# Row factors of two norms applied behind the gate product and the transposes, and output blocks transposed between gate blocks

## What was changed

`hT` becomes `xT` times the gain alone, and the first norm's row factor is applied to each gate block as it leaves PSUM (`gate_in`). The gate blocks use two banks in place of four; the first norm's sum stands behind gate block 0. `norm` of `eT` moves ahead of the expert loop. Behind the gate product each block gets the final gain (`xg`), is transposed right behind the next gate block (`rows_out`), and its square is added up on VectorE (`accy`); three products with a column of ones give the second norm's sums per token row. The factor is applied as the rows leave PSUM, three halves on ScalarE and three on VectorE, and the rows are stored in three pieces.

```diff
@@ -389,12 +389,19 @@
         dve_ch2, act_ch2 = sem("dve_ch2"), sem("act_ch2")
         X3 = [p + 4 * h for p in range(4) for h in range(2)]
         LAST = [bank[i] for i in (0, 5, 6, 7, 2, 3, 1, 4)]
+        GB = [bank[0], bank[5]]
+        OUT = [bank[i] for i in (7, 2, 3, 1, 4, 6)]
         X0 = [bank[i] for i in (1, 5, 0, 3)]
-        pe_end = Steps(sem("pe_end"), ["grms", "yrms"] + [f"out{i}" for i in range(6)])
+        pe_end = Steps(sem("pe_end"), ["grms", "yrms"])
         act_end = Steps(sem("act_end"), [f"sg{j}" for j in X3] + ["grs"]
-                        + ["sig0"] + [n for j in range(1, 8) for n in (f"sig{j}", f"sy{j - 1}")] + ["sy7", "yrs"])
-        dve_end = Steps(sem("dve_end"), [f"x3_{j}" for j in X3] + [f"hg{k}" for k in range(KC)] + [f"eN{k}" for k in range(KC)] + [f"x4_{j}" for j in range(8)]
-                        + [f"hy{k}" for k in range(KC)] + [f"out{i}" for i in range(6)])
+                        + ["sig0"] + [n for j in range(1, 8) for n in (f"sig{j}", f"sy{j - 1}")] + ["sy7", "yrt", "out0", "out2", "out4"])
+        dve_end = Steps(sem("dve_end"), [n for p in range(4) for n in (f"x3_{p}", f"x3_{p + 4}", f"hg{p}", f"hg{p + 4}")] + ["t0"]
+                        + [n for j in range(1, 8) for n in (f"t{j}", f"x4_{j - 1}", f"xg{j - 1}", f"acc{j - 2}") if n != "acc-1"]
+                        + ["x4_7", "xg7", "acc6", "acc7", "yrs", "out1", "out3", "out5"])
+        xg = ya
+        gt = [gl[:], Gs[:, 0:T]]
+        accy = back[0][:]
+        rsy = wAB[:, 0, :]
 
         w_in = a["w_in"][0].rearrange("(k p) c -> p k c", p=P)
         w1 = a["w1"].rearrange("l e (k p) f -> (l e) p k f", p=P)
@@ -582,10 +589,11 @@
                           orow[0:96, 8:10, :]).then_inc(d_out, 16)
             eng.dma_start(a["new_lru_h_p"].rearrange("l b (c x) -> (l b c) x", x=P), lrowo[0:8, :]).then_inc(d_out, 16)
             eng.dma_start(a["new_lru_h_s"].rearrange("l b (c x) -> (l b c) x", x=P), lrowo[8:72, :]).then_inc(d_out, 16)
-            sp_.wait_ge(dve_end.sem, dve_end.at("out5"))
-            eng.dma_start(a["y_prompt"][0].rearrange("(c p) d -> p c d", p=P), yrow[:, 0:2, :]).then_inc(d_out, 16)
-            eng.dma_start(a["y_sample"].rearrange("b t d -> (b t) d"), yrow[0:NS, 2, :]).then_inc(d_out, 16)
-            sp_.wait_ge(d_out, 16 * 8)
+            for c, dst in enumerate((a["y_prompt"][0, 0:P, :], a["y_prompt"][0, P:2 * P, :], a["y_sample"].rearrange("b t d -> (b t) d"))):
+                sp_.wait_ge(act_end.sem, act_end.at(f"out{2 * c}"))
+                sp_.wait_ge(dve_end.sem, dve_end.at(f"out{2 * c + 1}"))
+                eng.dma_start(dst, yrow[0:TOK[c][1], c, :]).then_inc(d_out, 16)
+            sp_.wait_ge(d_out, 16 * 9)
             sp_.wait_ge(state_out, 16 * 3 * G + 1)
 
 
@@ -865,26 +873,31 @@
             ch = Chain(act, act_ch2)
             for j in X3:
                 act.wait_ge(dve_end.sem, dve_end.at(f"x3_{j}"))
-                ch.step(act_f(sq[:, j, :], xT[:, j, :], ACT.Square), act_end, f"sg{j}")
+                ch.step(act_f(sq[:, j, :], xT[:, j, :], ACT.Square, scale=1.0 / 32), act_end, f"sg{j}")
+
             act.wait_ge(pe_end.sem, pe_end.at("grms"))
-            ch(act_f(rs, bP[0][:, 0:T], ACT.Ln, bias=EPS, scale=1.0 / D))
+            ch(act_f(rs, bank[6][:, 0:T], ACT.Ln, bias=EPS))
             ch.step(act_f(rs, rs, ACT.Exp, scale=-0.5), act_end, "grs")
 
             def square_x4(j):
                 act.wait_ge(dve_end.sem, dve_end.at(f"x4_{j}"))
-                ch.step(act_f(sq[:, j, :], xT[:, j, :], ACT.Square), act_end, f"sy{j}")
+                ch.step(act_f(sq[:, j, :], xT[:, j, :], ACT.Square, scale=1.0 / 32), act_end, f"sy{j}")
 
             for j in range(8):
-                act.wait_ge(gate_done, j + 1)
+                act.wait_ge(dve_end.sem, dve_end.at(f"t{j}"))
                 if j >= 2:
                     act.wait_ge(dve_end.sem, dve_end.at(f"x4_{j - 2}"))
-                ch.step(act_f(sg[j % 2], R4[j % 4][:, 0:T], ACT.Sigmoid), act_end, f"sig{j}")
+                ch.step(act_f(sg[j % 2], gt[j % 2], ACT.Sigmoid), act_end, f"sig{j}")
                 if j >= 1:
                     square_x4(j - 1)
             square_x4(7)
+            ch(act_f(gl[:, 0:1], ones[:, 0:1], ACT.Sqrt))
             act.wait_ge(pe_end.sem, pe_end.at("yrms"))
-            ch(act_f(rs, bP[1][:, 0:T], ACT.Ln, bias=EPS, scale=1.0 / D))
-            ch.step(act_f(rs, rs, ACT.Exp, scale=-0.5), act_end, "yrs")
+            ch(act_f(rsy[:, 0:2], bank[0][:, T:T + 2], ACT.Sqrt, bias=EPS))
+            ch.step(act_f(rsy[0:NS, 2:3], bank[0][0:NS, T + 2:T + 3], ACT.Sqrt, bias=EPS), act_end, "yrt")
+            act.wait_ge(dve_end.sem, dve_end.at("yrs"))
+            for c, (t0, n) in enumerate(TOK):
+                ch.step(act_f(yrow[0:n, c, 0:512], OUT[2 * c][0:n, :], ACT.Identity, scale=rsy[0:n, c:c + 1]), act_end, f"out{2 * c}")
 
 
         @block.vector
@@ -1240,6 +1253,9 @@
             ch(v.tensor_copy(rowid[:], cst[:, K_ROW:K_ROW + 1]))
             n_loops = dve.value_load(steps[0:1, NE + XSTEPS:NE + XSTEPS + 1], min_val=2, max_val=3)
             dve.sem_inc(cmb_done.sem, 4)
+            for k in range(KC):
+                ch(v.scalar_tensor_tensor(out=eT[:, k, :], in0=eT[:, k, :], scalar=par[:, C_GPLE + k:C_GPLE + k + 1],
+                                          in1=rs2, op0=ALU.mult, op1=ALU.mult))
             dve.wait_ge(act_mid.sem, act_mid.at("wrow"))
             dve.wait_ge(gathered.sem, BT)
             match_slots(lambda ins: ch.tell(ins, picked, 1))
@@ -1269,23 +1285,43 @@
                 dve.wait_ge(cmb_ready.sem, cmb_ready.at(n_loops, p + 1))
                 for h in range(2):
                     j = p + 4 * h
-                    v.tensor_tensor(xT[:, j, :], xT[:, j, :], LAST[2 * p + h][:, 0:T], ALU.add).then_inc(dve_end.sem, 1)
-
+                    ch.step(v.tensor_tensor(xT[:, j, :], xT[:, j, :], LAST[2 * p + h][:, 0:T], ALU.add), dve_end, f"x3_{j}")
+                for h in range(2):
+                    j = p + 4 * h
+                    v.tensor_scalar(hT[:, j, :], xT[:, j, :], par[:, C_GPG + j:C_GPG + j + 1], None, ALU.mult).then_inc(dve_end.sem, 1)
             dve.wait_ge(act_end.sem, act_end.at("grs"))
-            norm(hT, xT, C_GPG, rs, dve_end, "hg")
-            norm(eT, eT, C_GPLE, rs2, dve_end, "eN")
-            dve.wait_ge(dve_end.sem, dve_end.at("eN7"))
-            for j in range(8):
+
+            def gate_in(j):
+                dve.wait_ge(gate_done, j + 1)
+                if j >= 2:
+                    dve.wait_ge(act_end.sem, act_end.at(f"sig{j - 2}"))
+                ch.step(v.tensor_tensor(gt[j % 2], GB[j % 2][:, 0:T], rs, ALU.mult), dve_end, f"t{j}")
+
+            def gate_out(j):
                 dve.wait_ge(act_end.sem, act_end.at(f"sig{j}"))
                 ch(v.tensor_tensor(sgu, sg[j % 2], eT[:, j, :], ALU.mult))
                 ch.step(v.tensor_tensor(xT[:, j, :], xT[:, j, :], sgu, ALU.add), dve_end, f"x4_{j}")
-            dve.wait_ge(act_end.sem, act_end.at("yrs"))
-            norm(hT, xT, C_GFIN, rs, dve_end, "hy")
-            for i in range(6):
-                c, hf = i // 2, i % 2
-                n = TOK[c][1]
-                dve.wait_ge(pe_end.sem, pe_end.at(f"out{i}"))
-                ch.step(v.tensor_copy(yrow[0:n, c, 512 * hf:512 * hf + 512], bank[EB[i]][0:n, :]), dve_end, f"out{i}")
+                ch.step(v.tensor_scalar(xg[:, j, :], xT[:, j, :], par[:, C_GFIN + j:C_GFIN + j + 1], None, ALU.mult), dve_end, f"xg{j}")
+
+            def gate_sum(j):
+                dve.wait_ge(act_end.sem, act_end.at(f"sy{j}"))
+                ins = v.tensor_copy(accy, sq[:, 0, :]) if j == 0 else v.tensor_tensor(accy, accy, sq[:, j, :], ALU.add)
+                ch.step(ins, dve_end, f"acc{j}")
+
+            for j in range(8):
+                gate_in(j)
+                if j >= 1:
+                    gate_out(j - 1)
+                if j >= 2:
+                    gate_sum(j - 2)
+            gate_out(7)
+            gate_sum(6)
+            gate_sum(7)
+            dve.wait_ge(act_end.sem, act_end.at("yrt"))
+            ch(v.reciprocal(rsy[:, 0:2], rsy[:, 0:2]))
+            ch.step(v.reciprocal(rsy[0:NS, 2:3], rsy[0:NS, 2:3]), dve_end, "yrs")
+            for c, (t0, n) in enumerate(TOK):
+                ch.step(v.tensor_scalar(yrow[0:n, c, 512:1024], OUT[2 * c + 1][0:n, :], rsy[0:n, c:c + 1], None, ALU.mult), dve_end, f"out{2 * c + 1}")
 
 
         @block.tensor
@@ -1670,27 +1706,33 @@
             for p in range(4):
                 put_back(p, LAST[2 * p:2 * p + 2])
 
-            pe.wait_ge(dve_end.sem, dve_end.at("x3_0"))
-            rms(bP[0], sq, pe_end, (act_end, "sg"), X3)
-            for j in range(8):
+            def gate(j):
                 if j % 2 == 0:
                     pe.wait_ge(w_land[j // 2], n_loops * (8 * LS) + 16)
-                if j >= 4:
-                    pe.wait_ge(act_end.sem, act_end.at(f"sig{j - 4}"))
+                if j >= 2:
```

(29 more changed lines are left out.)

## What the kernel has to compute

```python
def rmsnorm(y, g):
    return y * rsqrt(mean(y * y, axis=-1) + EPS) * g

x = x + merged @ w_out
x = x + hier_moe(rmsnorm(x, g_ffn), ...)              # 16 experts
e = rmsnorm(p @ w_ple_proj, g_ple)
x = x + sigmoid(rmsnorm(x, g_ple_gate) @ w_ple_gate) * e
y = rmsnorm(x, g_final)                               # 256 + 32 tokens, 1024 channels, float32
```

## The kernel as it stood

| | |
|---|---|
| time, median of 3 runs | 1106.71 us (1106.45 to 1107.41) |
| time of the profiled execution | 1105.57 us |
| its span | 1103.5 us |
| busy: PE, DVE, ACT | 961.2, 590.8, 411.2 us |
| granted TensorE clock, 1037 to 1048, 1048 to 1082, 1082 to 1104 us | 0.95, 0.92, 0.79 |
| DMA share in the same three stretches | 0.00, 0.00, 0.14 |

### One profiled run, no edit

How to read it: one execution, slowest core, us unless ns; L and a number is a source line. 1 busy time by engine, 2 the same in 40 slices (tenths; PEclk the granted TensorE clock), 3 DMA queues, 4 the chain that set the end, 5 groups by cost and what they waited for, 6 DMA issues and landing times.

```text
span 1103.5 us, 16870 instructions
## 1 busy us (share of the span) xinstructions
PE 961.2 (87%) x5421; PEld 711.1 (64%) x5421; DVE 590.8 (54%) x1062; ACT 411.2 (37%) x685; POOL 168.7 (15%) x206
## 2 busy tenths in 40 slices
PE   5497887988889888898877999986999999999895
PEld 3386766867668776687765998775444344444474
DVE  2675875758757587575875553123334233333443
ACT  3454563645536355363655331161111111111322
POOL 0043241232412414124140000000000000000000
PEclk9898998989989899898996999986999999999998
DMA  7171351814518144171543750770699999999101
GB/s 183 39 180 44 101 156 38 214 43 113 144 38 214 43 128 128 48 204 43 147 125 97 203 163 18 263 301 1 246 384 381 390 387 388 383 388 374 52 1 43
DMA packets 208584, 188.48 MB, mean 171 GB/s; under 512 B 7985, under 2 KB 166377, under 8 KB 208553
## 3 DMA queue, kind: packets, MB, share of 16 engines
q1 hardware_dynamic: 207336, 187.12, 53.0%
q10 hardware_dynamic: 1216, 0.96, 0.3%
HBM read 176.85 MB, written 11.21 MB: 170 GB/s over the span
## 4 chain that ended last, share of the span: by engine, by line
PE 68%; DVE 14%; ACT 9%; issue 6%; DMA 1%; DVEq 1%; ACTq 0%; SPq 0%
PE bank L1634 10%; PE bank L1337 6%; PE bank L1338 6%; PE bank L1339 6%; PE bank L1604 5%; PE bank L1662 5%; PE bank L1497 4%; PE bank L1611 4%; PE bank L1412 3%; PE bank L1684 3%; PE bank L1517 3%; PE bank L1501 2%; PE bank L1321 2%; DVE wlo L927 2%; DVE ii L1058 2%
## 5 line engine op out<-in xcount | busy, mean ns | idle before, releaser
L1337 PE MATMUL bank<-h_hi,whi 128*128 128x288 f32 x640 | 208.3, 326 | 29.1 <-DVE wlo L927 29.1
L1338 PE MATMUL bank<-h_lo,whi 128*128 128x288 f32 x640 | 200.2, 313 | 0.0
L1339 PE MATMUL bank<-h_hi,wlo 128*128 128x288 f32 x640 | 199.3, 311 | 0.0
L1337 PEld LDWEIGHTS bank<-h_hi,whi 128*128 128x128 f32 x640 | 131.8, 206 | 46.6 <-DVE wlo L927 33.1
L1338 PEld LDWEIGHTS bank<-h_lo,whi 128*128 128x128 f32 x640 | 131.8, 206 | 0.4
L1339 PEld LDWEIGHTS bank<-h_hi,wlo 128*128 128x128 f32 x640 | 131.5, 205 | 0.0
L1252 DVE TENSOR_TENSOR xT<-xT,bank 128x288 f32<-128x288 f32 x128 | 49.5, 449 | 150.8 <-PE bank L1611 150.8
L678 ACT ACTIVATE whi<-wb 128x1024 fp32r<-128x1024 f32 x82 | 86.7, 1059 | 99.9 <-PE bank L1339 95.7
L927 DVE TENSOR_TENSOR wlo<-wb,whi 128x1024 fp32r<-128x1024 f32 x82 | 103.5, 1263 | 20.2 <-ACT whi L678 12.3
L1604 PE MATMUL bank<-pick,htok 96*128 96x256 f32 x240 | 61.2, 398 | 4.0 <-DVE AB L1237 4.0
L858 ACT ACTIVATE Gs<-bank 128x512 f32<-128x512 f32 x16 | 9.6, 597 | 142.8 <-PE bank L1634 142.8
(11 more groups left out here) (341 smaller groups left out, 1643.2 us busy)
## 6 DMA issues: line engine op xcount, KB each, us to landing
wb<-in_w SPq DMA_DIRECT2D x80, 1024.0 KB, 8.5
wb<-in_w_in SPq DMA_DIRECT2D x80, 512.0 KB, 4.0
wb3a<-in_w SPq DMA_DIRECT2D x16, 1024.0 KB, 8.4
arena<-in_state_ssd SPq DMA_DIRECT2D x16, 512.0 KB, 5.6
out_new_ssd_s<-arena SPq DMA_DIRECT2D x16, 512.0 KB, 5.9
wb<-in_w_br_ssd SPq DMA_DIRECT2D x16, 512.0 KB, 3.9
wb<-in_w_br_lru SPq DMA_DIRECT2D x8, 512.0 KB, 3.8
wb<-in_w_out SPq DMA_DIRECT2D x8, 512.0 KB, 5.0
```

The lines of the kernel that those rows point to most:

```text
L1337: mm(bP[i % 2][:, 0:T], hi, h_hi[:, k, :], start=(k == 0), stop=False)
L1338: mm(bP[i % 2][:, 0:T], hi, h_lo[:, k, :], start=False, stop=False)
L1339: ins = mm(bP[i % 2][:, 0:T], lo, h_hi[:, k, :], start=False, stop=(k == KC - 1))
```

## Timing with the edit

Change in run time: +0.52%.

The changed kernel takes 1112.28 us (median of 5, 1111.05 to 1112.46) beside 1106.71 (1105.36 to 1107.59): ratio 1.0052, 95% interval 1.0039 to 1.0064. It is slower by about 5.6 us. The span of its profiled execution is 1109.0 us, where it was 1103.5.

A forecast was written before the change was run, and what follows sets the result against it. One chain led by TensorE's gate blocks was taken to set the end of the last 66 us, with nothing in flight from memory. +1.6, +14, -7.8 and about -1.5 net about +6: 1112 us, range 1107 to 1117.

The forecast's parts named there:

- The wait between blocks: Behind each gate block TensorE waits about 2.1 us for VectorE; with transposes at 0.68 the period is 7.05, five add 14.
- The front: Before the steady gate blocks: sixteen VectorE operations end near 1045.5, block 2 near 1062.3 instead of 1060.7, +1.6 us.
- The end: From the last gate block to the last copy: 8.6 us in place of 16.4, a gain of 7.8.
- The stores: At the kernel's end, storing the rows in three smaller pieces gives back about 1.5 us.
- Moving the embedding's scaling: Scaling the embedding moves into an idle stretch of 12.86 us and costs nothing.
- The sum: Over the whole tail, front, five periods, end and stores net about +6 us, giving 1112 us.
- the sign: Whole kernel: slower, chance 0.72; within 0.2%, 0.16; faster by over 0.2%, 0.12.
- The way to no loss: In the tail, a higher clock, 3.9 us blocks, 0.25 us gain operation and more store overlap save 5 to 6: near 1106.5.

## Review

### Why the prediction was right

**The main cause.** The change is slower by 5.6 us because TensorE, which takes its instructions in order, stands behind the transposes of block j-1 until VectorE has taken block j out of PSUM and then finished block j-1: 2.00 us behind each gate block from block 2 on (the eight are counted from 0). Before block 2 it stands for 3.48 us, there because VectorE's first finished block needs the first norm's root, which ends at 1052.50, and a sigmoid with its table load of 1.28. These waits outweigh what the change saves. With only VectorE's two steps swapped, so that block j-1 is finished while TensorE computes block j, the waits of 2.00 went, that of 3.48 stayed, and the kernel took 1097.85 us, 14.4 less than the change. With only the transposes one block later both went, and it took 1092.19, 20.1 less and 1.2% below the kernel before the change. With two more VectorE operations per block it took 1121.20, and the wait became 2.98. The rest of the change, taken together, is a gain, then; the order of two lists made it a loss. What each part is worth by itself no run tried.

The Trainium skill's page "TensorE: Matmul & The Clock Gate", in "Part 3: Packing small matmuls", The mechanism, says that matrix products start and end strictly in program order. The traces agree: products of the next gate block never started ahead of a waiting transposition, though nothing else held them up. In the change block 2 starts at 1056.69, right behind the transposes that waited until 1056.31, and with the transposes last it starts 0.30 us after block 1.

**The wait between blocks: right, its total in part by luck.** The prediction named this wait and put it at 2.1 us, transposes at 0.68 and a block at 4.26, a period of 7.05, and so 2.8 more for each of five blocks, 14 in all. Measured were 1.98 from block end to transposes, 0.55 and 3.90: 6.43 at full clock. Five full-clock blocks before the change take 5 x 3.88 = 19.4, so waits and transposes add 12.8. One of the five blocks, block 6, ran at a granted clock of 0.71 and took 5.49 us, which brings the five periods to 1096.27 - 1062.44 = 33.8 us. The added time is 14.4, but 1.7 of it, in that block and the transposes ahead of it, comes of a lowered clock that the prediction did not have.

**The front: mis-sized, +1.6 forecast, +0.2 measured.** The prediction divided the 34.11 us of the old gate blocks by eight and put the end of the old block 2 at 1060.7. But the first of them took 7.0 us, at a granted clock of 0.50 for most of it, and the others 3.88. Counted back from the last block the old block 2 ended at 1082.06 - 19.4 = 1062.7, 25.2 us after the start of `put_back`, which adds the last expert's rows; after the change it is 25.4. The new end of block 2, forecast at 1062.3, came at 1062.44 by errors that offset: VectorE's sixteen operations ended at 1043.79, not 1045.5, and block 2, at a clock of 0.71, took 5.58 us, not 4.26. Hiding the first norm's sum and root behind gate blocks 0 and 1 gained nothing, because TensorE then waited 3.48 us for the first finished block and ran the next one slowly. With the transposes one block later it does gain: block 2 ends at 1057.02, 20.2 us after the start.

**The end: right, a little large.** From the last gate block to the last row out of PSUM it was 16.4 us and is 9.3, a gain of 7.1, not 7.8. The ten VectorE operations took the 4.8 us that were forecast; the column sums, root and reciprocal took 2.2 (1101.07 to 1103.27), not 1.6. The column sums ran at a granted clock of 0.50 there, in 1.22 us; with the transposes one block later they ran at 0.99, in 0.77.

**The stores: right in size.** The prediction put the gain of three pieces in place of two at 1.5 us. From the last copy to the span's end it was 5.0 us and is 3.4, 1.6 less; no run had the pieces alone.

**Moving the embedding's scaling: right.** The prediction let it go into idle time at no cost. It takes 4.40 us of VectorE ahead of the expert loop, where 7.5 us of idle time are left; the operation behind it starts at 774.99, where it was 775.36.

**The sum.** +0.2 + 14.4 - 7.1 - 1.6 is 5.9; the tail began 0.4 us earlier in the profiled execution: 5.5, the difference of the two spans (1109.0 - 1103.5). The forecast was +6.3 by its terms, and 1112 us beside 1112.28 looks closer than it was: the front came out 1.4 lower and the waits with the transposes 1.2 lower, and a lowered clock in block 6 (1.7) and a smaller gain at the end (0.7) filled that in. The mechanism was right, and so was the sign; that the number came so close was luck.

**The way to no loss did not come.** The prediction's strongest way to no loss was that waiting lets the granted clock rise and a block shorten to 3.9 us. Blocks did take 3.9 us, but seven of eight had done so before the change as well, and the waits went with a lower clock, not a higher one: the two slow blocks give back 3.3 us, about as much as the slow first block before (3.1).

### What to carry to other kernels

When work is put between the blocks of an in-order engine, compare the moment its data exist with the moment the engine reaches it: one block of distance was worth some 20 us here and cost nothing. Check the feeding engine's list as well, since a step that waits for the newest block holds up a step for the older one that is ready to run. An idle share says nothing about such a wait: VectorE idled through most of every block and still set the pace.

### What the runs showed of the hardware that was not expected

Some waits of TensorE cost more than their length. In the change block 2, behind the wait of 3.48 us, and block 6, one of five behind waits of 2.00, ran at a mean granted clock of 0.71, between the levels of 1.2 and 2.4 GHz, and took 5.5 us in place of 3.9. With VectorE's order swapped the single wait of 3.48 us stayed, and the block right behind it had a clock of 0.70; with the transposes last or one block later TensorE stood for 0.30 us at most between gate blocks, and none was below 1.00. The Trainium skill's page "TensorE: Matmul & The Clock Gate", "HAM oscillation", says that idle gaps between bursts of products, waits for DMA in its example, bring the clock down to the lower level; the traces agree in kind, with waits of 3.48 and 2.00 us. With two more VectorE operations per block, two of the five blocks behind waits of 2.98 were hit, at 0.69. Which of the blocks behind equal waits are hit was not settled.

In the chains three transposes take 0.55 us when they follow a wait (1070.85 in the change) and 0.33 when TensorE comes to them without one (1057.02 with the transposes one block later). The granted clock was 1.00 in both stretches, so this difference is not the clock.
